# The choice of experts without filler matmuls on TensorE

### Which function is being tuned?

```python
e_logits = jnp.take_along_axis(e_logits, g_idx[:, :, None], axis=1)[:, 0]
top_l, top_i = lax.top_k(e_logits, TOP_K)
gate = jax.nn.softmax(top_l, axis=-1) * g_gate
...
return (jax.nn.silu(xi @ w1[e]) * (xi @ w3[e])) @ w2[e]
```

### What does the change do?

The three whole filler matmuls and the shorter fourth go, in both layers, with the helper. Nothing else is different.

```diff
-            def keep_warm(n, bank):
-
-                for _ in range(n):
-                    pe.matmul(ps[:, bank, :], ident, cst[:, 0:512], start=True, stop=True)
...
             def positions1(l):
 
                 pe.matmul(ps[:, POSB[l], NE:2 * NE], ones, msk[:, 0, :], start=True, stop=False)
-                keep_warm(1, NBANK[2 * l + 2][1])
                 pe.wait_ge(rt_m, 2 * l + 2)
                 pe.matmul(ps[:, POSB[l], NE:2 * NE], tri, msk[:, 1, :], start=False, stop=True).then_inc(rt_p, 1)
-                pe.matmul(ps[:, NBANK[2 * l + 2][1], 0:320], ident, cst[:, 0:320], start=True, stop=True)
...
                 pick(0, range(3, 8))
-                keep_warm(2, NBANK[i][1])
                 positions1(l)
```

### What did one profiled run look like?

The page is one execution under the profiler, slowest core; times in us unless marked ns, Lnnn a source line. Parts: engine busy times, 40 slices in busy tenths (PEclk is TensorE's granted clock), DMA queues, the critical chain, the costliest instruction groups (busy, mean ns, idle before and its releaser), DMA issues.

```text
span 1179.2 us, 11762 instructions
## 1 busy us (share of the span) xinstructions
PE 877.6 (74%) x5174; PEld 414.2 (35%) x5174; DVE 234.5 (20%) x437; ACT 181.8 (15%) x385; POOL 16.9 (1%) x10
## 2 busy tenths in 40 slices
PE   9999998383966565656999999976565657565676
PEld 7677543121522121212367655422121212121222
DVE  2434351010011010100126443310101111101012
ACT  3233221000000000000036331200000000000002
POOL 0400000000000000000000000000000000000000
PEclk9999999786998778877999999997777878877899
DMA  9985579999999999999999319999999999999997
GB/s 341 243 280 238 218 291 428 430 427 429 418 428 427 427 427 430 428 428 426 412 279 408 120 32 411 424 427 427 429 427 426 429 428 427 428 428 429 426 420 263
DMA packets 86649, 444.06 MB, mean 377 GB/s; under 512 B 35008, under 2 KB 49728, under 8 KB 63936
## 3 DMA queue, kind: packets, MB, share of 16 engines
q1 hardware_dynamic: 85872, 442.04, 92.5%
q10 hardware_dynamic: 720, 1.19, 0.3%
HBM read 442.16 MB, written 1.05 MB: 376 GB/s over the span
## 4 chain that ended last, share of the span: by engine, by line
PE 47%; DMA 46%; DVE 2%; issue 2%; SPq 1%; ACT 1%; DVEq 0%
DMA ring<-in_moe_w 46%; PE ps L828 13%; PE ps L832 7%; PE ps L689 4%; PE ps L998 4%; PE ps L725 4%; PE ps L1075 2%; PE ps L801 2%; PE ps L814 2%; SPq L544 1%; PE ps L717 1%; PE ps L698 1%; PE ps L708 1%; DVE work L1597 1%; PE ps L642 1%
## 5 line engine op out<-in xcount | busy, mean ns | idle before, releaser
L828 PE MATMUL ps<-ring,work 128*32 128x512 f32 x2032 | 271.9, 658 | 149.2 <-DMA ring<-in_moe_w 143.7
L832 PE MATMUL ps<-ring,work 128*32 128x512 f32 (+1 forms) x1088 | 141.5, 678 | 109.0 <-DMA ring<-in_moe_w 106.2
L828 PEld LDWEIGHTS ps<-ring,work 128*32 128x32 f32 x2032 | 80.6, 120 | 327.6 <-issue 327.3
L832 PEld LDWEIGHTS ps<-ring,work 128*32 128x32 f32 x1088 | 40.0, 126 | 199.2 <-issue 189.6
L1746 DVE TENSOR_TENSOR xres<-xres,ps 128x512 f32<-128x512 f32 (+1 forms) x68 | 44.6, 657 | 283.7 <-PE ps L801 283.7
L689 PE MATMUL ps<-ring 128*128 128x384 f32 x192 | 63.9, 489 | 0.0
L1737 DVE TENSOR_TENSOR work<-work,ps 128x512 f32<-128x512 f32 x16 | 11.0, 688 | 253.8 <-PE ps L828 253.8
L814 PE MATMUL ps<-xs,work 128*128 128x512 f32 x112 | 54.1, 628 | 9.8 <-issue 9.1
L801 PE MATMUL ps<-work 128*128 128x512 f32 (+1 forms) x136 | 59.7, 580 | 1.6 <-ACT work L1341 1.6
L1353 ACT COPY work<-ps 128x512 f32<-128x512 f32 x28 | 16.4, 587 | 217.1 <-PE ps L832 217.1
L1332 ACT COPY work<-ps 128x256 f32<-128x256 f32 x16 | 6.0, 373 | 268.6 <-PE ps L860 268.6
(11 more groups left out here) (260 smaller groups left out, 699.7 us busy)
## 6 DMA issues: line engine op xcount, KB each, us to landing
ring<-in_moe_w SPq DMA_DIRECT2D x187, 2048.0 KB, 31.5
ring<-in_w_out SPq DMA_DIRECT2D x4, 2048.0 KB, 18.9
ring<-in_na_w_in SPq DMA_DIRECT2D x7, 1024.0 KB, 11.9
ring<-in_gla_w_in SPq DMA_DIRECT2D x2, 3072.0 KB, 16.2
ring<-in_moe_w SPq DMA_DIRECT2D x4, 1024.0 KB, 29.1
ring<-in_moe_w SPq DMA_DIRECT2D x8, 512.0 KB, 11.1
ring<-in_na_w_in SPq DMA_DIRECT2D x1, 3072.0 KB, 20.1
ring<-in_na_rpb SPq DMA_DIRECT2D x12, 192.0 KB, 5.3
```

The costliest lines, as they stand in the source:

```text
L828: return pe.matmul(ps[32 * e:32 * e + 32, 4 + m, :], xsel[:, k, 32 * e:32 * e + 32], w, start=k == 0, stop=k == KC - 1, tile_position=(0, ...
L832: return pe.matmul(ps[32 * e:32 * e + 32, bank, 0:w.shape[-1]], actT[:, j, 32 * e:32 * e + 32], w, start=j == 0, stop=j == 3, tile_positio ...
```

### How long did it take before?

| | |
|---|---|
| time, median of 3 runs (lowest to highest) | 1182.29 us (1180.75 to 1184.32) |
| profiled execution: its own time, its span | 1180.97 us, 1179.2 us |
| mean granted TensorE clock, share of full speed | 0.881 |
| busy share of TensorE matmul, VectorE, ScalarE | 74%, 20%, 15% |
| chain that ended last: TensorE, DMA, VectorE | 47%, 46%, 2% |
| filler matmuls, line 636 (two instructions each) | 12 instructions, median 592 ns |
| filler matmuls, line 770 | 4 instructions, median 474 ns |
| DMA share in 744 to 748 and 748 to 752 us (second layer, after the change's place) | 1.02, 1.00 |

### Did it help?

New time over old: 1.0031, so close to no change.

The changed kernel took 1186.16 us (median of 15 runs, 1183.38 to 1190.3) against 1182.09 us for the kernel before (median of 15 runs, 1180.75 to 1184.54). The ratio is 1.0031, with a 95% interval of 1.0021 to 1.0042: about 0.3% slower. The profiled execution of the changed kernel took 1184.08 us, its span is 1182.3 us against 1179.2 us, so it is one of the quicker executions of this kernel. The mean granted clock over the whole span is 0.881 in both, and so does not show the change; its place has to be looked at by itself.

A forecast was written before the change was run, and what follows sets the result against it. VectorE's chain of choosing experts was taken to set the pace. With at most 0.1 to 0.2 us per layer saved and the clock expected to hold, the time was to stay: 1182.4 us, range 1180.2 to 1186.0 us.

The forecast's parts named there:

- VectorE's chain sets the pace: At the choice of experts, VectorE's chain and not TensorE sets the pace, so the 1.88 us of fillers sit in a wait that stays.
- TensorE stood idle 0.64 and 0.56 us behind its fillers: TensorE's idle time before the triangular positions matmul (0.64 us) and before the gathering of tile 1 (0.56 us).
- Without fillers the positions matmul drains sooner: At the choice of experts, removing fillers lets the positions matmul drain sooner, at most 0.1 to 0.2 us per layer.
- The clock holds: TensorE's clock holds through waits of some 2.5 and 0.8 us at the choice, at better than even odds; time stays.
- a wait seen elsewhere in the trace: A wait of over 3 us without any matmul, after which the clock fell and 1.7 us of full-speed work was lost.
- the strongest way to the other side: Clock falls in both layers, twice 1.7 us or some more: 1186.5 us; chance 0.17 for slower by over 0.3%.
- In the first layer a delay reaches the end: At the first layer's first projection, DMA share is 0.49 as loads wait for slots TensorE frees; a delay reaches the end.
- In the second layer it should be hidden: Behind the second layer's choice, DMA share is 1.00 and more, so a little TensorE time should be hidden.

### Why was the prediction wrong about the clock, and what it had right?

The main cause of the slowdown is TensorE's clock. Without the fillers it falls from 2.4 to 1.2 GHz about the end of TensorE's wait for VectorE's choice of experts, and the 16 matmuls that gather tile 1 run at the low clock: 3.61 us in place of 2.05 us in the first layer, and 3.68 us in place of 2.05 us in the second. With the fillers taken out of one layer alone, gathering was slow in that layer (3.51 or 3.64 us) and 2.05 us in the other, and the kernel took 0.14% longer in either case. Both layers together took 0.31% longer (interval 0.21 to 0.42%) in one set of runs and 0.54% (0.39 to 0.68%) in another. Over all profiles the clock fell at six of six places without fillers, at one of two with fillers of 32 columns, and at none of four with the whole ones.

The forecast was 1182.4 us, with a range up to 1186.0 us and most of the chance on a change within 0.3%. The measured 1186.16 us lies 0.16 us past the end of that range, and 0.31% (0.21 to 0.42%) on the border of the forecast change. That they lie no farther out is no support for the reasoning: its sum held nothing for the clock, which was the main effect, and its range stopped short of the 1186.5 us that it gave for a fall in both layers.

Point by point:

- *VectorE's chain sets the pace, so the fillers cost no time.* Right. From the logits to the start of the gathering was 5.96 us with them and 5.97 us without. One reading behind it was not: that TensorE stood idle 0.64 and 0.56 us behind its fillers. Those are idle times of the weight loads alone. The matmuls of the fillers were busy 2.00 us of 160 to 162 us and 1.95 us of the next 2 us, so they filled the wait almost to its end.
- *Without fillers the positions matmul drains sooner, for 0.1 to 0.2 us per layer.* Wrong by its whole, small size: the same two numbers leave nothing.
- *The clock holds, since the waits of about 2.5 and 0.8 us are shorter than a wait seen elsewhere in the trace, and are broken by small matmuls.* This is the step that failed. The waits came out close to the forecast, at 2.46 and 0.68 us, but the clock fell in both layers in each of the two profiles of the changed kernel. The step took one fall, after a long wait without any matmul, for a bound on what makes it fall; that row only showed that such a wait is enough, not that it is needed. Nor were small matmuls in the wait enough to hold the clock: with the fillers cut to 32 columns, all in their places, it fell again in one of the two layers, and the kernel took 0.26% longer (interval 0.13 to 0.39%).
- *If it falls in both layers, 1.7 us each or some more is lost, and the time is 1186.5 us.* This was given as the strongest way to the other side, and it is what happened: 1186.16 us. The 1.7 us was taken from a fall elsewhere and is the right size for one profile (1.70 us of full-speed time withheld in the first layer, 1.56 us of it lost by TensorE). It isn't the only size: a second profile of the same kernel has 3.42 us withheld and 2.86 us lost there. So the closeness of 1186.5 to 1186.16 us is in part luck: the same kernel took 1189.25 us in a second set of runs. The measured times are also spread more widely, from 1183.38 to 1190.3 us where the kernel before has 1180.75 to 1184.54 us.
- *In the first layer a delay reaches the end, since the loads wait for slots there.* The runs agree. Behind the choice the loads of the changed kernel stood still until 172.0 us, those of the kernel before until 170.0 us, and the kernel without fillers in the first layer alone took 0.14% longer (interval 0.02 to 0.26%).
- *In the second layer it should be hidden, since the loads keep busy.* Not borne out. There too the loads slowed behind the fall: in the three profiles in which the clock fell in the second layer they moved 295, 295 and 311 GB/s in 752 to 756 us, and 418, 406 and 422 GB/s in the three in which it held. The kernel without fillers in the second layer alone took 0.14% longer (interval 0.03 to 0.24%).

How much of the second layer's loss is hidden can't be read from one pair of profiles. VectorE's first addition of results in the experts of the second layer, and the first addition of the next group of experts, before (L1746):

```profile
771.74 0.69 DVE L1746 TENSOR_TENSOR xres<-xres,ps 128x512 f32<-128x512 f32 x1 [9.31 <-PE ps L801]
...
824.32 0.69 DVE L1746 TENSOR_TENSOR xres<-xres,ps 128x512 f32<-128x512 f32 x1 [20.01 <-PE ps L801]
```

after (L1738):

```profile
775.67 0.69 DVE L1738 TENSOR_TENSOR xres<-xres,ps 128x512 f32<-128x512 f32 x1 [9.31 <-PE ps L793]
...
827.39 0.69 DVE L1738 TENSOR_TENSOR xres<-xres,ps 128x512 f32<-128x512 f32 x1 [19.89 <-PE ps L793]
```

and with the fillers out of the second layer alone (L1749):

```profile
774.47 0.69 DVE L1749 TENSOR_TENSOR xres<-xres,ps 128x512 f32<-128x512 f32 x1 [9.31 <-PE ps L804]
...
826.96 0.69 DVE L1749 TENSOR_TENSOR xres<-xres,ps 128x512 f32<-128x512 f32 x1 [19.89 <-PE ps L804]
```

The changed kernel is 3.93 us late at the first and 3.07 us at the second, as if about 0.9 us of the second layer's 1.6 us were taken up by the loads; the other kernel is 2.73 and 2.64 us late, as if almost nothing were. Such delays also wander without the change: between the choices of the two layers the kernel with its fillers in the first layer took 1.51 us longer than the kernel before, though no clock fell at its first choice.

What stays open: why the same kernel came out at a ratio of 1.0031 in one set of 15 runs and 1.0054 in another of 5 runs. Two lengths of the fall, 1.70 and 3.42 us withheld, are shown by one profile each; that the share of executions with the longer one differs between sets would explain it, and is only argued, since the other timed runs have no profile. The Trainium skill, TensorE: Matmul & The Clock Gate, section "What's actually happening", says that the default state of the array is throttled and that activity releases it, and that the check of activity runs by its own beat, not by the kernel's start. Two lengths of the fall at the same waits (2.46 and 0.68 us in both profiles of one kernel) are what such a beat would allow, but no run here moves the beat, so none shows it.

### What carries over to other kernels?

A matmul whose result nobody reads can be worth its place: where TensorE waits for another engine and what comes next is TensorE's work on the path to the end, fillers in the wait cost nothing (5.96 against 5.97 us here) and save what the low clock behind it costs (some 1.5 to 2.9 us per place here). That an instruction stands in the wait is no guard by itself: fillers of 32 columns let the clock fall in one layer of two, where fillers of 512 and 320 columns held it in both. And a fall of the clock found once in a trace shows a sufficient condition, never the mildest one.

### What did the runs show of the hardware that was not expected?

The clock fell after a longest empty wait of 2.46 us, with a matmul pair at either end of it. With filler matmuls of 32 columns in both layers and a longest wait of 1.79 us, it fell in one layer and held in the other within one execution. The Trainium skill's page TensorE: Matmul & The Clock Gate, section "What's actually happening", ties the low clock to idleness; another section, "A second HAM failure mode: psum-queue depth-cycling", tells of a kernel in which frequent short pauses between groups of matmuls make the clock go back and forth. The falls here, around pauses of 2.46 and 0.68 us with little work between them, are nearer to the second, but they are single falls after two pauses, and no run here shows the going back and forth.

A fall doesn't cost what it withholds: in the first layer 1.56 us were lost of 1.70 us withheld, and 2.86 us of 3.42 us. In the second case TensorE was waiting during part of it: the granted clock of 0.65 in 162 to 164 us means 1.40 us at 1.2 GHz, and 0.68 us of these 2 us were a wait for VectorE.
